# Reordering the work at the stage borders of an eight-core transformer trunk

## What was changed

An FFN's first group, now of four m, is walked by blocks: all four m for block 0, then for block 1, and so on. The last norm steps (n2 of block 2, n1 and n2 of block 3) come between those blocks; for the FFN that also feeds K/V, the second gain's multiplies ("kv") too. In the recurrence they come around the first item, in K/V around the K projection. The first FFN begins with the norms of two blocks; the first block of x comes in two halves. The recurrence's input weights have a place of their own and are asked for in the last group of the first FFN. The attention output weights come through two buffers, as soon as the last Q projection is done, ahead of the reload of h; the last norm before the last FFN goes between the output projections. The first weights of an FFN are asked for in the stage before where their place is free.

```diff
-FGROUPS = [[0, 1, 2, 3, 4], [5, 6, 7, 8, 9], [10, 11, 12, 13], [14, 15, 16, 17], [18, 19, 20, 21]]
+FGROUPS = [[0, 1, 2, 3], [4, 5, 6, 7, 8], [9, 10, 11, 12, 13], [14, 15, 16, 17], [18, 19, 20, 21]]
...
+    k = IN_NORM[s]
+    if s < 3:
+        for m in FGROUPS[0]:
+            yield "win", s, m
+        for m in FGROUPS[0]:
+            yield "wout", s, m
+    if s == 0:
+        yield "n1", 0, 0, 7
+        yield "n2", 0, 0
+        yield "n1", 0, 1, 7
+    for tb in range(NTB):
+        for m in FGROUPS[0]:
+            yield "up", s, m, tb
+        if s == 0:
+            if tb < 3:
+                yield "n2", 0, tb + 1
+            if tb < 2:
+                yield "n1", 0, tb + 2, 7
+        elif tb == 0:
+            yield "n2", k, 2
+            yield "n1", k, 3, 7
+        elif tb == 1:
+            yield "n2", k, 3
+        if s == 2 and tb:
+            for t in ((), (0,), (1, 2), (3,))[tb]:
+                yield "kv", t
...
         else:
+            if s == 0:
+                yield ("rg_weights",)
             for tb in range(NTB):
                 for mo in range(KD):
-                    yield "down", gi, mo, tb
-                for st in norm_behind(tb):
+                    yield "down", s, gi, mo, tb
+                for st in norm_behind(OUT_NORM[s], tb):
                     yield st
...
-def norm_last():
-    yield "n2", NTB - 2
-    yield "n1", NTB - 1
-    yield "n2", NTB - 1
...
     yield "x", 0
+    yield "n2", 1, 2
+    yield "n1", 1, 3, 7
     yield "cast", 0
...
         yield "gates", i
+        if i == 0:
+            yield "n2", 1, 3
...
+                        self.units += [("O", u[1], mo) for mo in range(4)]
+                        self.units += [("N", u[1] - 1)] if u[1] else []
+                        self.units += [("O", u[1], mo) for mo in range(4, KD)]
...
+                if self.now[0][0] == "N":
+                    yield "n1", 5, self.now[0][1], self.now[1]
...
+    yield "n2", 4, 2
+    yield "n1", 4, 3, 7
     f = Filler(proj_units(0, [("K", range(NTB))]), [0, 1, 2, 3])
     for st in f.flush():
         yield st
+    yield "n2", 4, 3
...
+            wo = wo or st == ("free", "Q", 3)
             yield st
+            if st[0] == "n1":
+                todo.append((i + 3, ("n2", 5, st[2])))
-        if p == 3 and hh < 8:
+        if (wo or p == 3) and hh < 8:
             yield "wo", hh
             hh += 1
...
+                elif what == "kv":
+                    tb = st[1]
+                    q.wait_ge(up, (1, NFF - 1, NTB - 1))
+                    for c in range(KD):
+                        stt(XC[:, c, ts(tb)], HT0[:, c, ts(tb)], cv("kv_norm", c), root(3, tb), ALU.mult, ALU.mult).then_inc(*normed.up((3, tb, "kv_norm", c)))
...
-                    q.wait_ge(wof_in[hh % 3], hh)
-                    tensor_scalar(WO[:, hh, :], WOF[hh % 3], dv("gsub"), None, ALU.mult).then_inc(*wo_sb.up(hh))
+                    q.wait_ge(wof_in[hh % 2], hh)
+                    q.wait_ge(rot, ("Q", 3, NTB - 1))
+                    tensor_scalar(WO[:, hh, :], WOF[hh % 2], dv("gsub"), None, ALU.mult).then_inc(*wo_sb.up(hh))
...
+                elif what == "rg_weights":
+                    for half, dst in ((1, WRX), (0, WRB)):
+                        q.go(e.dma_start(out=dst, in_=wri_v[:, :, half * D:(half + 1) * D])).then_inc(*wri_in[1 - half].up(0))
+                    q.wait_ge(down, (0, 3, KD - 1, NTB - 1))
+                    q.go(e.dma_start(out=WRG, in_=rg_gate_w[0].rearrange("n (k p) g -> p n k g", p=128))).then_inc(*wrg_in.up(0))
...
-                    if hh >= 3:
-                        q.wait_ge(wo_sb, hh - 3)
+                    if hh >= 2:
+                        q.wait_ge(wo_sb, hh - 2)
                     else:
-                        q.wait_ge(proj_ps, ("V", 3, 15))
-                        q.wait_ge(rot, ("Q", 3, NTB - 1))
-                    q.go(e.dma_start(out=WOF[hh % 3], in_=w_o[0][hh * 128:(hh + 1) * 128, :])).then_inc(*wof_in[hh % 3].up(hh))
+                        q.wait_ge(proj_ps, ("Q", 3, NTB - 1, 1))
+                    q.go(e.dma_start(out=WOF[hh % 2], in_=w_o[0][hh * 128:(hh + 1) * 128, :])).then_inc(*wof_in[hh % 2].up(hh))
```

More of the change, by code:

```diff
@@ L104, in end, with norm_behind @@
             self.held = None
+IN_NORM = {0: 0, 1: 2, 2: 3, 3: 5}
+OUT_NORM = {0: 1, 1: 3, 2: 4, 3: 6}
 def ffn_order(s):
[L110 to L113, removed]
+    k = IN_NORM[s]
[24 more added lines that the diff above has]
+                yield "kv", t
+    for m in (4, 5, 6):
+        yield "win", s, m
     for gi, grp in enumerate(FGROUPS):
-        for m in grp:
+        for m in grp if gi else ():
             if m + 3 < NFF:
-                yield "win", m + 3
+                yield "win", s, m + 3
             for tb in range(NTB):
-                yield "up", m, tb
+                yield "up", s, m, tb
         if gi + 1 < len(FGROUPS):
             for m in FGROUPS[gi + 1]:
-                yield "wout", m
-        if gi + 1 < len(FGROUPS):
+                yield "wout", s, m
             for mo in range(KD):
                 for tb in range(NTB):
-                    yield "down", gi, mo, tb
+                    yield "down", s, gi, mo, tb
         else:
+            if s == 0:
+                yield ("rg_weights",)
             for tb in range(NTB):
                 for mo in range(KD):
-                    yield "down", gi, mo, tb
-                for st in norm_behind(tb):
+                    yield "down", s, gi, mo, tb
+                for st in norm_behind(OUT_NORM[s], tb):
                     yield st
[L135 to L140, removed]
-def norm_last():
-    yield "n2", NTB - 2
-    yield "n1", NTB - 1
-    yield "n2", NTB - 1
+def norm_behind(k, tb):
+    if tb >= 2:
+        yield "n2", k, tb - 2
+    if tb >= 1:
+        yield "n1", k, tb - 1, 7
 def rg_order():
@@ L161, in rg_order @@
                 yield "out", pending, mo
-            for st in norm_behind(pending):
+            for st in norm_behind(2, pending):
                 yield st
@@ L172, in rg_order @@
         yield "out", pending, mo
-    for st in norm_behind(pending):
-        yield st
-    for st in norm_last():
+    for st in norm_behind(2, pending):
         yield st
@@ L227, in emit @@
                 self.now = [self.units.pop(0), self.bank(), 0]
+                if self.now[0][0] == "N":
+                    yield "n1", 5, self.now[0][1], self.now[1]
+                    self.credit -= KD
+                    self.now = None
+                    continue
             unit, bank, k = self.now
@@ L264, in attn_order @@
     hh = 0
+    wo = False
     yield "s", 0
@@ L279, in attn_order @@
         for st in f.emit((9.0 if kt == 0 else 1.7) if p < 3 else (4.0 if kt == 0 else 1.5)):
+            wo = wo or st == ("free", "Q", 3)
             yield st
-        if p == 3 and hh < 8:
+            if st[0] == "n1":
+                todo.append((i + 3, ("n2", 5, st[2])))
+        if (wo or p == 3) and hh < 8:
             yield "wo", hh
             hh += 1
+        if p == 3 and (hd, qb, kt) == (0, 2, 0):
+            for m in FGROUPS[0]:
+                yield "win", 3, m
+            for m in FGROUPS[0]:
+                yield "wout", 3, m
         yield "pv", i
@@ L301, in attn_order @@
     held, f.between = f.between, []
+    late = []
     for st in f.flush():
         yield st
+        if st[0] == "n1":
+            late.append(("n2", 5, st[2]))
     f.between = held
-    f.credit = 0.0
-    yield ("swap",)
-    for st in f.emit(16.0):
+    for st in f.emit(4 * KD):
         yield st
[L309 to L319, removed]
+    for st in late:
+        yield st
+    for st in f.flush():
+        yield st
 BLOCKS = []
@@ L403, in build_program, with root, at @@
         SG = [view(R2, 65536 + i * 2048, F32, (NB,)) for i in range(2)]
+        ROOT3 = RSTD + [view(R2, 16384 + i * 2048, F32, (NB,)) for i in range(2)]
+        SQ5 = [view(R2, 16384 + i * 1024, BF16, (NB,)) for i in range(4)]
+        ROOT5 = [view(R2, 69760 + i * 2048, F32, (NB,)) for i in range(2)]
+        def root(k, tb):
+            return ROOT3[tb] if k == 3 else ROOT5[tb % 2] if k == 5 else RSTD[tb % 2]
         G = view(R2, 0, BF16, (5, T))
-        WIN = [view(R2, 20480 + i * 4096, BF16, (2, KD, 128)) for i in range(4)]
+        WIN_A = [view(R2, 20480 + i * 4096, BF16, (2, KD, 128)) for i in range(4)]
+        WIN_B = [view(R1, 32768 + i * 4096, BF16, (2, KD, 128)) for i in range(4)]
+        WIN_OF = [WIN_A, WIN_B, WIN_A, WIN_A]
         WOUT = [view(R2, 36864 + i * 2048, BF16, (D,)) for i in range(10)]
[L408 to L414, removed]
+        OUTS = [view(R0, 32768 + i * 16384, F32, (KD, NB)) for i in range(2)]
+        WRX = view(R1, 32768, BF16, (KD, D))
+        WRB = view(R1, 49152, BF16, (KD, D))
+        WRG = view(R2, 40960, BF16, (4, 2, 512))
+        WRO = view(R2, 0, BF16, (KD, D))
+        def at(i):
+            return 16384 + i * 2048 if i < 12 else 49152 + (i - 12) * 2048
```

(166 more changed lines are left out.)

72 lines of the change are left out of this document (32 added, 40 removed).

## The computation

```python
for l in range(DEPTH):                      # DEPTH = 2, D_MODEL = 1024, D_FF = 2816
    if l == N_A_LAYERS:                     # 1
        k1, k2, v = shared_kv(h, kv_norm, w_kv, cos, sin)      # norm of h, projection, rotary
    h = h + 0.5 * swiglu_ffn(rmsnorm(h, ffn1_norm[l]), ffn1_w_in[l], ffn1_w_out[l])
    u = rmsnorm(h, mix_norm[l])
    if l < N_A_LAYERS:
        h = h + rglru_block(u, rg_w_in[l], ..., rg_w_out[l], rg_b_out[l])
    else:
        h = h + diff_attn_layer(u, k1, k2, v, diff_w_q[j], ..., diff_w_o[j], ...)
    h = h + 0.5 * swiglu_ffn(rmsnorm(h, ffn2_norm[l]), ffn2_w_in[l], ffn2_w_out[l])
return rmsnorm(h, final_norm)
```

## Baseline

| | |
|---|---|
| time, median of 3 runs | 3091.14 us |
| the profiled execution's own time | 3091.21 us |
| its span, slowest core | 3089.7 us |
| spans of the 8 cores | 3075.1 to 3089.7 us |
| mean granted TensorE clock of that core | 0.941 |
| TensorE busy | 2719.3 us (88%) |
| VectorE busy | 1402.7 us (45%) |
| ScalarE busy | 970.5 us (31%) |
| longest waits of TensorE | for ScalarE 192.8 us in 57 waits, for VectorE's gate product 49.7 us in 22, for the DMA of rg_w_in 22.7 us in one |

### Profiler output for the unedited kernel

One profiled execution on the slowest core, in us unless ns is written; L12 is line 12 of the kernel. 1 busy time (PEld: TensorE's weight loads), 2 busy tenths in 40 slices (PEclk: granted clock), 3 DMA queues, 4 the chain that ended last, 5 costly groups with the idle time before them and its releaser, 6 DMA issues.

```text
span 3089.7 us, 34167 instructions; the slowest of 8 cores (3075.1 to 3089.7 us)
## 1 busy us (share of the span) xinstructions
PE 2719.3 (88%) x13792; PEld 1216.3 (39%) x13792; DVE 1402.7 (45%) x2358; ACT 970.5 (31%) x1860; POOL 341.7 (11%) x580
## 2 busy tenths in 40 slices
PE   5999997576759999996999999688889599999996
PEld 2444442222214444442444444345545243444442
DVE  3323446565653333436423445664554444323345
ACT  3011113667762101122011113156667363011113
POOL 1010000121221000000010000021212120010000
PEclk9999999788879999998999999899999699999998
DMA  8442222400025232322342223310100422343202
GB/s 164 45 48 26 29 28 33 63 1 0 1 27 64 24 37 35 41 21 31 45 48 34 21 28 102 106 34 23 32 22 23 155 27 33 38 48 39 32 12 109
DMA packets 230861, 133.62 MB, mean 43 GB/s; under 512 B 187824, under 2 KB 197296, under 8 KB 230576
## 3 DMA queue, kind: packets, MB, share of 16 engines
q0 software_dynamic: 200192, 82.85, 22.7%
q1 hardware_dynamic: 30512, 48.59, 4.8%
HBM read 189.08 MB, written 16.78 MB: 67 GB/s over the span
## 4 chain that ended last, share of the span: by engine, by line
PE 72%; DVE 12%; ACT 7%; DMA 3%; issue 2%; SPq 2%; POOL 2%; DVEq 0%; ACTq 0%; POOLq 0%
PE ps L539 72%; ACT R L704 7%; DVE R L849 6%; DVE R L852 3%; DVE R L845 1%; POOL R L1128 1%; DMA R<-xT 1%; DMA R<-rg_w_in 1%; SPq L1183 1%; DVE R L951 1%; DMA R<-diff_w_o 1%; ACT L704 1%; DVE EC L1047 0%; POOL EC L1123 0%; SPq L1192 0%
## 5 line engine op out<-in xcount | busy, mean ns | idle before, releaser
L539 PE MATMUL ps<-R 128*128 128x512 bf16 (+3 forms) x13440 | 2629.2, 356 | 300.2 <-ACT R L704 152.0
L539 PEld LDWEIGHTS ps<-R 128*128 128x128 bf16 (+1 forms) x13440 | 1187.2, 99 | 1731.4 <-issue 269.7
L704 ACT ACTIVATE R<-ps 128x512 bf16<-128x512 f32 (+6 forms) x1148 | 569.7, 545 | 1738.3 <-PE ps L539 1705.2
L852 DVE TENSOR_TENSOR R<-R,ps 128x512 bf16<-128x512 f32 x352 | 241.7, 687 | 966.8 <-ACT R L704 966.8
L849 DVE SCALAR_TENSOR_TENSOR R<-ps,R 128x512 f32<-128x512 f32 x640 | 440.7, 691 | 204.4 <-PE ps L539 204.4
L704 ACT ACTIVATE R<-R 128x512 bf16<-128x512 f32 (+1 forms) x444 | 242.8, 623 | 229.8 <-PE ps L539 126.5
L849 DVE SCALAR_TENSOR_TENSOR R<-R,EC 128x512 bf16<-128x512 f32 (+2 forms) x480 | 281.3, 643 | 40.0 <-ACT R L704 33.2
L1082 POOL DMA_DIRECT2D R<-ffn_w_in x88 | 110.3, 1265 | 1478.3 <-PE ps L539 1477.4
L852 DVE TENSOR_TENSOR R<-ps,R 128x512 f32<-128x512 f32 x160 | 103.6, 685 | 147.3 <-PE ps L539 146.8
L1146 POOL TENSOR_TENSOR R<-R,EC 128x128 bf16<-128x128 bf16 x256 | 104.1, 422 | 448.4 <-ACT R L704 445.4
L539 PE MATMUL ps<-R,EC 128*128 128x512 bf16 x224 | 85.9, 445 | 51.7 <-ACT R L704 40.8
(11 more groups left out here) (29 smaller groups left out, 225.3 us busy)
## 6 DMA issues: line engine op xcount, KB each, us to landing
R<-ffn_w_in POOLq DMA_DIRECT2D x88, 512.0 KB, 6.9
R<-ffn_w_out POOLq DMA_DIRECT2D x88, 256.0 KB, 9.4
R<-xT SPq DMA_DIRECT2D x4, 2048.0 KB, 26.9
h_spill<-R SPq DMA_DIRECT2D x4, 2048.0 KB, 7.7
R<-R SPq DMA_DIRECT2D x256, 32.0 KB, 1.9
R<-h_spill SPq DMA_DIRECT2D x4, 2048.0 KB, 20.0
outT<-R SPq DMA_DIRECT2D x4, 2048.0 KB, 7.3
R<-rg_w_in POOLq DMA_DIRECT2D x2, 2048.0 KB, 24.4
```

What stands on the lines that cost most here:

```text
L539: return q.go(e.matmul(out, lhsT, rhs, start=first, stop=final, skip_group_check=shared))
L704: return q.go(e.activation(out, in_, func, bias=bias, scale=scale))
L852: return q.go(e.tensor_tensor(out, in0, in1, op))
```

## Expected

TensorE was taken to bound the four FFNs, other engines the recurrence and attention, with savings only in gaps between stages. Gains of 129 us less 15 gave 114 us, so 2977 us, range 2940 to 3020.

## On the chip

Change in run time: -0.82%.

The changed kernel took 3064.76 us (median; before 3089.95 beside it), 0.9918 of the time before, 95% interval 0.9895 to 0.994: 25 us faster, where 114 us were forecast.

A forecast was written before the change was run, and what follows sets the result against it.

The forecast's parts named there:

- The norm's tail hides between FFN blocks, at a few us more for K/V multiplies: FFN heads: delayed norm work fits between blocks; kv multiplies ahead of the gate products cost a few us more.
- the border between the FFNs: Between the two FFNs: VectorE finishes three blocks of two-gain norms with TensorE idle half the time; 22 us counted.
- The first FFN starts earlier because two blocks of x suffice: Kernel start: first FFN matmul needs two blocks of x, not four (31.0 us on chain); weights share DMA, so 8 us.
- The recurrence's weights, asked for early, and the norm's tail behind the first item: Border into the recurrence: input weights (30.5 us) cost nothing if asked for earlier; with the norm's tail, 36 us.
- The output weights ahead of the reload: Attention output weights, 18.5 us on the chain behind the reload, should be hidden in front of it: 30 us.
- the way to the other side: Strongest counter-case: output weights hold VectorE and stretch attention, moved norms stretch the recurrence, gains eaten: 3110 us.
- The squares between blocks: FFN blocks: TensorE waits at the delayed norm for eight squares, some 5 us, four or five times.
- the tail after the recurrence: After the recurrent stage: a shorter norm tail saves 12 us, an estimate.
- the Q norm: The second Q norm moves earlier and saves 8 us, an estimate.
- the last FFN: Before the last FFN: 15.9 us of VectorE work go behind other blocks, saving 13 us.

## Looking back

### Why the prediction was wrong

The direction was right and the size was not: 114 us were forecast, 25 came. The main cause is that the moved work was placed in VectorE's order ahead of work that TensorE needed: norm and K/V multiplies ahead of the gate products of the FFN heads, and scalings of the output weights, still waiting for their loads, ahead of attention's copies out of PSUM. With the same work on VectorE in another order, the multiplies inside the blocks and the scalings later and spread out, the kernel took 3010 us instead of 3065. That is 55 of the 89 us that were missing (52 by ratios to the kernel before, run beside each); the rest lies in terms that were sized too large, taken up below.

- *The norm's tail hides between FFN blocks, at a few us more for K/V multiplies.* This step failed: the few us were 36, 13 in the first FFN's head and 23 in the third's, by the kernel with the multiplies moved inside the blocks (3029 us). Placed behind all four gate products of a block, the multiplies stand in front of the next block's. In the third FFN 16 of them took 10.7 us and TensorE stopped for 5.7, twice, and a third time for 5.6 behind eight that stood ahead of the first down's additions; after the first of these stops 64 products took 15.7 instead of 14.0 us, the first 3.4 us of them at a granted clock of 0.50, the lower of its two levels (1.2 GHz). Eight at a time inside a block, the stops fell to 0.4 us and the head from 85 to 64 us. Of the 22 us forecast for the border between the FFNs 4.8 came; with the multiplies inside the blocks the same stretch was 28 us shorter than before the change (479.7 against 507.6). The Trainium skill, page "DVE: scalar operands, raw-bit mode, write accounting and state across instructions", section "5. Flops that outlive an instruction", says: "The DVE's queue is one in-order queue". The trace agrees: a gate product whose input was ready at 1434.0 us began at 1441.8, right behind the sixteenth multiply.
- *The first FFN starts earlier because two blocks of x suffice: 8 us.* It ended 17.6 us later. TensorE's first products did start 18 us earlier (29.2 instead of 47.5), but the next weights were not there until 43.3 us, when with the old head all of x had landed too (42.7), so little could be won; each block then waited for its norm. With the old head back the kernel took 3046 to 3050 us, 15 to 19 less. Of the loss 12.8 us are VectorE's order, by the kernel with the multiplies inside the blocks; that head was still 5.8 us behind the old one, and what those are made of no run separates.
- *The recurrence's weights, asked for early, and the norm's tail behind the first item: 36 us.* The mechanism was right; the size was that of the chain's piece, 30.5 us, where TensorE had waited only 22.7 us for the load, since the norm's tail ran under it. Measured: 23.7 us for the border (21 by the median core); asked for late again, with all else as changed, the kernel took 3083 us, 18 us more (21 by the ratios). This is the main part of the gain that was kept. With no load to hide under, the multiplies now stand in the first item's way: TensorE waits for VectorE's scalings of the recurrence 11.8 us there, where it waited 4.8.
- *The output weights ahead of the reload: 30 us.* Right where it was looked for, 27.8 us. But 16 were given back just before: VectorE reached the scalings before the DMA queue had issued the loads, stood for 9.5 us, and the copies behind it kept TensorE 12.5 us. This is the way to the other side that was named, though only in part of its size. With the scalings later and at every third step only, that wait was 0.4 us and the kernel 13 us faster.
- *The squares between blocks: some 5 us each.* About right. TensorE takes up the sums 1.2 us after the last product and is paced by the squares, 4.0 us for eight sums that would take 1.7 at the rate of the products: about 3.5 us each. There are five such places in the FFNs, so some 17 us, against the 15 taken off for them. The Trainium skill, page "TensorE: Matmul & The Clock Gate", section "Step-by-step: what each phase is for", says that matmuls "stay in program order"; the trace agrees: in the third FFN the products of the next block, whose norm was done, came only behind these sums.
- *The estimates for the tail after the recurrence (12), the Q norm (8) and the last FFN (13).* They gave 2.9, -0.9 and 1.4 us. Those for the two tails came from the length of the tail, in which TensorE had work too: it was busy 22.8 of 30 us from 900 to 930 us in the kernel before. Ahead of the first attention scores TensorE still waits 10.7 us for the copies of the rotated K and Q (11.2 before), which the change leaves alone. These three, together some 30 us short, were not tried by a run; they are read from the two traces, and why each fell short is not shown.

### What to carry to other kernels

To move work off the path, give it a place in its engine's own order: look up what stands behind it there, and how long TensorE's buffers last (here two pairs of banks, 6.9 us of products, took eight multiplies of 5.4 us and not sixteen, while the two banks of the down products did not take even eight: TensorE stopped 5.6 us). A step that waits for a load belongs where the load has landed, not where it may first be issued. And count a wait by what TensorE waited, not by the length of the chain's piece, for other work may lie under the same piece.

### What the runs showed of the hardware

A stop of TensorE costs more than its length: after 5.7 us of waiting 64 products took 15.7 us, where the kernel that waits 0.4 us did them in 14.0 us at a granted clock of 1.00. The windows up to the stop and behind it (length; busy us of TensorE, its weight loads, VectorE, ScalarE and GpSimd; granted clock; DMA share; GB/s) show where the time went: the clock was 1.00 (2.4 GHz) while TensorE worked, 0.50 (1.2 GHz) for the first products after the wait, and then 1.00 again.

```profile
1434.00:1437.00 3.00, 2.86 (x14) 1.08 (x11) 3.00 (x5) 0.14 (x2) 0.00 (x0) 1.00 0.00 0
1442.50:1446.00 3.50, 3.44 (x9) 1.24 (x10) 0.60 (x2) 0.00 (x0) 0.00 (x0) 0.50 0.02 5
1446.00:1450.00 4.00, 4.00 (x20) 1.84 (x19) 0.69 (x1) 0.60 (x1) 0.00 (x0) 1.00 0.00 0
```

The first column group's weights allowed products at 29.2 us, and the second's, 512 KB in the same queue, only at 43.3 us while x was landing; in the whole kernel the median landing of such a load is 7.2 us.
